# Spreading VectorE's second-part work over the slots of a hybrid decoder layer, mixing the short convolution's tiles with the gates, and taking the last two output tiles row tile by row tile

### Which function is being tuned?

```python
def reference(x, norm_g, w_in, gate_b, conv_a_w, conv_a_b, ln_a_g, ln_a_b, w_a_out,
              lam_q1, lam_k1, lam_q2, lam_k2, subln_g, w_b_out, conv_c_w, w_c_out, w_o, final_g):
    h = rmsnorm(x, norm_g[l])                       # x: (1, 2048, 1024) float32, one layer
    proj = h @ w_in[l]
    (a_val, a_gate, a_z, q, k, v, b_z, c_b, c_c, c_x, c_z, gates) = jnp.split(proj, SPLIT_IDX, axis=-1)
    u = a_val * jax.nn.sigmoid(a_gate)
    u = causal_depthwise_conv(u, conv_a_w[l]) + conv_a_b[l]            # 31 taps
    u = jax.nn.silu(layernorm(u, ln_a_g[l], ln_a_b[l]))
    y_a = (u * jax.nn.silu(a_z)) @ w_a_out[l]
    o = diff_attention(qh, kh, vh, lam)             # 4 heads, (softmax(q1 k1) - lam softmax(q2 k2)) v, causal
    o = rmsnorm(o, subln_g[l], SUBLN_EPS) * (1.0 - lam_init)
    y_b = (o * jax.nn.silu(b_z)) @ w_b_out[l]
    yc = c_b * causal_depthwise_conv(c_c * c_x, conv_c_w[l])           # short convolution, 3 taps
    y_c = (yc * jax.nn.silu(c_z)) @ w_c_out[l]
    g = jax.nn.sigmoid(gates + gate_b[l]).reshape(b, s, N_BRANCH, D_MODEL)
    merged = g[:, :, 0] * y_a + g[:, :, 1] * y_b + g[:, :, 2] * y_c
    x = x + merged @ w_o[l]
    return rmsnorm(x, final_g)
```

### Which lines change?

The list OWN is reordered from the third gate on: the sixteen tiles of the short convolution (cc, cx, cb, cz of each head), which stood in one block between the gates ga and gb, are set among the gates. VECTOR_LOS names the weight tiles of the second part whose low parts VectorE makes; all others go to GpSimd. For tiles 12 to 79, VectorE had 29 (19, 22, 25 to 30, 47 to 54, and the odd ones from 55) and now has 20. The tables of lags are shifted; the partial results of attention are added up by a table of their own (ADD_LAGS) instead of in the slot of the matmuls with the values; the selection of queries and four steps of the layer normalisation are moved by some slots, with its last product split in two. A semaphore wait ahead of a head's last product with the values asks for two freed parts instead of three. The last two tiles of the output projection are done for row tile 0 first, then for row tile 1. In the diff, lags and names ending in AT count slots.

```diff
@@ -107,9 +107,12 @@
 OWN = ([(kind, h) for h in range(H) for kind in ("ag", "av")]
        + [("az", h) for h in range(H)]
        + [("q", 0), ("bz", 0), ("q", 1), ("bz", 1), ("ga", 0), ("q", 2), ("bz", 2), ("ga", 1), ("q", 3), ("bz", 3)]
-       + [("ga", m) for m in range(2, M_OUT)]
-       + [(kind, h) for h in range(H) for kind in ("cc", "cx", "cb", "cz")]
-       + [("gb", m) for m in range(M_OUT)])
+       + [("ga", m) for m in range(2, 5)]
+       + [("cc", 0), ("cx", 0), ("ga", 5), ("cb", 0), ("ga", 6), ("cz", 0)]
+       + [("cc", 1), ("cx", 1), ("ga", 7), ("cb", 1), ("gb", 0), ("cz", 1)]
+       + [("cc", 2), ("cx", 2), ("gb", 1), ("cb", 2), ("gb", 2), ("cz", 2)]
+       + [("cc", 3), ("cx", 3), ("gb", 3), ("cb", 3), ("gb", 4), ("cz", 3)]
+       + [("gb", m) for m in range(5, M_OUT)])
 MIX_AT = len(OWN)
 YB_AT = MIX_AT + 2 * M_OUT
 FIN_AT = YB_AT + M_OUT // 2
@@ -135,7 +138,8 @@
 
 
 
-POOL_TO = YB_AT - AHEAD
+
+VECTOR_LOS = (12, 15, 21, 22, 25, 27, 33, 43, 51, 55, 63, 65, 67, 69, 74, 75, 76, 77, 78, 79)
 POOL_PARTS = 4
 
 
@@ -144,11 +148,7 @@
     s = w - KV_TILES
     if s < 0:
         return s % 2 == 0
-    if s < FIRST + AHEAD or s >= POOL_TO:
-        return s < POOL_TO or s % 2 == 0
-    if s - 3 >= MIX_AT:
-        return s % 2 != 1
-    return OWN[s - 3][0] not in ("ga", "gb")
+    return s not in VECTOR_LOS
 
 
 def lo_handed_over(w):
@@ -198,21 +198,25 @@
 HEAD_END = [UNIT_SLOT[HEAD_UNITS * h + HEAD_UNITS - 1] for h in range(H)]
 
 SUM_LAG = 1
-SCALE_LAGS = ((1, 3, 5, 6, 7),) * (H - 2) + ((1, 3, 4, 5, 6), (1, 1, 1, 2, 3))
-COMB_LAGS = ((2, 4, 6, 7, 8),) * (H - 2) + ((2, 4, 5, 6, 7), (2, 2, 2, 3, 4))
-TURN_LAGS = ((4, 6, 8, 9, 10),) * (H - 2) + ((4, 6, 7, 8, 9), (3, 4, 5, 6, 7))
-PV_LAGS = ((6, 8, 10, 11, 12),) * (H - 2) + ((6, 8, 9, 10, 11), (4, 5, 6, 7, 8))
-O_LAGS = tuple(lags[-1] for lags in PV_LAGS)
-SELECT_AT = [FIRST + 3] + [UNIT_SLOT[HEAD_UNITS * h + 3] for h in range(H - 1)]
+SCALE_LAGS = ((2, 4, 6, 8, 10), (2, 4, 6, 7, 8), (2, 4, 5, 6, 7), (1, 1, 2, 3, 4))
+COMB_LAGS = ((3, 5, 7, 9, 11), (3, 5, 7, 8, 9), (3, 5, 6, 7, 8), (2, 2, 3, 4, 5))
+TURN_LAGS = ((4, 6, 8, 10, 12), (4, 6, 8, 9, 10), (4, 6, 7, 8, 9), (3, 4, 5, 6, 7))
+PV_LAGS = ((6, 8, 10, 12, 14), (6, 8, 10, 11, 12), (6, 8, 9, 10, 11), (4, 5, 6, 7, 8))
+ADD_LAGS = ((6, 9, 11, 13, 15), (6, 9, 11, 12, 13), (6, 8, 9, 10, 11), (4, 5, 6, 7, 8))
+O_LAGS = tuple(lags[-1] for lags in ADD_LAGS)
+SELECT_AT = [FIRST + 3] + [UNIT_SLOT[HEAD_UNITS * h + 3] + 3 for h in range(H - 1)]
+SELECTED_AT = SELECT_AT[:1] + [s + 1 for s in SELECT_AT[1:]]
 
 CONV_FROM = TICK["own", 1] + 2
 CONV_TO = len(PART1) - 4
 LN_SUM_AT = FIRST
 LN_MEAN_AT = LN_SUM_AT + 2
-LN_VAR_AT = LN_SUM_AT + 5
+LN_SQSUM_AT = LN_SUM_AT + 5
+LN_VAR_AT = LN_SUM_AT + 7
 LN_SPREAD_AT = LN_SUM_AT + 9
-LN_TANH_AT = LN_SUM_AT + 12
-LN_PROD_AT = LN_SUM_AT + 15
+LN_TANH_AT = LN_SUM_AT + 11
+LN_PROD_AT = LN_SUM_AT + 14
+LN_PROD2_AT = LN_SUM_AT + 17
 ZA_AT = LN_SUM_AT + 19
 RES_AT = 70
 
@@ -449,6 +453,7 @@
         conv_done, ln_sum, ln_sq, ln_sqsum, ln_var, ln_pow, ln_n, ln_tanh, zaf_ready, za_hi, za_lo = (
             sem("conv_done"), sem("ln_sum"), sem("ln_sq"), sem("ln_sqsum"), sem("ln_var"),
             sem("ln_pow"), sem("ln_n"), sem("ln_tanh"), sem("zaf_ready"), sem("za_hi"), sem("za_lo"))
+        ln_widened = sem("ln_widened")
         acc_ready, merged_ready, mt_hi, mt_lo = sem("acc_ready"), sem("merged_ready"), sem("mt_hi"), sem("mt_lo")
         fin_done, fin_tile, row_added, rsq_done, rvar_ready, rpow_done, row_ready = (
             sem("fin_done"), sem("fin_tile"), sem("row_added"), sem("rsq_done"), sem("rvar_ready"),
@@ -794,7 +799,7 @@
                     wait(pe, ob_free, PARTS_O * (h - 1) + 3)
                 if i in (1, 2, 4):
 
-                    wait(pe, ob_free, PARTS_O * h + {1: 0, 2: 1, 4: 3}[i])
+                    wait(pe, ob_free, PARTS_O * h + {1: 0, 2: 1, 4: 2}[i])
                 if i < HEAD_UNITS - 1:
                     pe.wait_ge(v_loaded[first // CHUNK], 16 * (h + 1))
                 names = UNIT_QUERIES[i]
@@ -845,12 +850,12 @@
                     mm = pe.transpose(LN_SUMS[:, t * P:(t + 1) * P], lnst[:, 4, t:t + 1].to_broadcast([P, P]), identf[:, :])
                 mm.then_inc(ln_summed, 1)
 
-            def final_tile(i):
+            def final_tile(i, tiles):
                 W = split_slot(KV_TILES + FIN_AT + i)
                 if i == 0:
                     pe.wait_ge(exp_done, UNITS)
                 pe.wait_ge(mt_lo, i + 1)
-                for t in range(NT):
+                for t in tiles:
                     rows = slice(t * P, (t + 1) * P)
                     if i < KT - 1:
                         order = [(ml, wl_, half) for ml, wl_ in ((0, 0), (0, 1), (1, 0)) for half in range(2)]
@@ -862,7 +867,7 @@
                                        start=(i == 0 and ml == 0 and wl_ == 0), stop=(i == KT - 1 and ml == 1))
                         if i == KT - 1 and ml == 1:
                             mm.then_inc(fin_done, 1)
-                if i < KT - 1:
+                if i < KT - 2:
                     mm.then_inc(fin_tile, 1)
 
             pe.wait_ge(const_pool, 5)
@@ -908,9 +913,16 @@
                         pe.wait_ge(zb_lo, H)
                     for i in range(2):
                         y_group(GROUP["yb", 2 * (s - YB_AT) + i], s, ZB, i * KB * P)
-                else:
+                elif s < SLOTS - 2:
                     weight_ready(KV_TILES + s)
-                    final_tile(s - FIN_AT)
+                    final_tile(s - FIN_AT, range(NT))
+                elif s == SLOTS - 2:
+
+                    for t in range(NT):
+                        for i in (KT - 2, KT - 1):
+                            if t == 0:
+                                weight_ready(KV_TILES + FIN_AT + i)
+                            final_tile(i, (t,))
                 if s == LN_MEAN_AT - 1:
                     ln_mean_group()
                 if s == LN_VAR_AT - 1:
@@ -1139,7 +1151,7 @@
                     o_square(h)
                 for h in o_stage_at(s, 5):
                     zb_hi_head(h)
-                for h, i in of_head_at(s, PV_LAGS):
+                for h, i in of_head_at(s, ADD_LAGS):
                     if i > 0:
                         o_copy(h, i - 1)
                 for k in units_at(s):
@@ -1587,8 +1599,11 @@
 
             def ln_product():
                 dve.wait_ge(ln_tanh, 1)
-                step(dve.scalar_tensor_tensor(out=UC[:, :, :], in0=AS, scalar=1.0, in1=UC[:, :, :],
-                                              op0=ALU.add, op1=ALU.mult))
+                dve.scalar_tensor_tensor(out=UC[:, :, :], in0=AS, scalar=1.0, in1=UC[:, :, :],
+                                         op0=ALU.add, op1=ALU.mult).then_inc(ln_widened, 1)
+
+            def ln_gated():
+                dve.wait_ge(ln_widened, 1)
                 dve.scalar_tensor_tensor(out=UC[:, :, :], in0=UC[:, :, :], scalar=0.25, in1=SZA[:, :, :],
                                          op0=ALU.mult, op1=ALU.mult).then_inc(zaf_ready, 1)
 
@@ -1727,8 +1742,8 @@
                     o_clamp(h)
                 for h in o_stage_at(s, 2):
                     o_var(h)
-                if s in SELECT_AT:
-                    early_selected(SELECT_AT.index(s))
+                if s in SELECTED_AT:
+                    early_selected(SELECTED_AT.index(s))
                 if s <= MIX_AT and OWN[s - 1][0] == "cx":
                     short_taps(OWN[s - 1][1])
                 if s == LN_SUM_AT:
@@ -1736,7 +1751,7 @@
                     dve.tensor_reduce(ACCS[:, 0, :], UC[:, :, :].rearrange("p h n -> p n h"), AX.X, ALU.add).then_inc(ln_sum, 1)
                 if s == LN_MEAN_AT:
                     ln_center()
-                if s == LN_VAR_AT - 2:
+                if s == LN_SQSUM_AT:
                     dve.wait_ge(ln_sq, 1)
                     dve.tensor_reduce(ACCS[:, 0, :], AS.rearrange("p h n -> p n h"), AX.X, ALU.add).then_inc(ln_sqsum, 1)
                 if s == LN_VAR_AT:
@@ -1747,6 +1762,8 @@
                     ln_apply()
                 if s == LN_PROD_AT:
                     ln_product()
+                if s == LN_PROD2_AT:
+                    ln_gated()
                 for u in TAPS.get(len(PART1) + s - FIRST, ()):
                     conv_tap(*u)
                 if YB_AT <= s < FIN_AT:
```

### What does the profiler show before the change?

How to read it: one execution, slowest core, us unless ns; L and a number is a source line. 1 busy time by engine, 2 the same in 40 slices (tenths; PEclk the granted TensorE clock), 3 DMA queues, 4 the chain that set the end, 5 groups by cost and what they waited for, 6 DMA issues and landing times.

```text
span 515.6 us, 9043 instructions; the slowest of 8 cores (508.1 to 515.6 us)
## 1 busy us (share of the span) xinstructions
PE 471.7 (91%) x3338; PEld 443.3 (86%) x3338; DVE 333.8 (65%) x740; ACT 241.6 (47%) x468; POOL 195.1 (38%) x267
## 2 busy tenths in 40 slices
PE   0699999999999999999978699999979998999994
PEld 0688899998989899998977699899979998999973
DVE  0846447667676777643444578878878788755945
ACT  3644223333222423313746587748647756444442
POOL 3450403214040323024834403969850122546550
PEclk9999999999999999999989999999999999999997
DMA  8999885775949477434899666766855554444722
GB/s 227 336 256 262 238 202 170 154 235 138 248 95 228 131 181 229 123 83 123 195 277 299 168 208 203 283 187 204 289 189 197 185 183 142 146 163 163 283 86 81
DMA packets 43302, 100.40 MB, mean 195 GB/s; under 512 B 4031, under 2 KB 20799, under 8 KB 43259
## 3 DMA queue, kind: packets, MB, share of 16 engines
q1 hardware_dynamic: 43259, 99.83, 65.4%
HBM read 81.99 MB, written 17.83 MB: 194 GB/s over the span
## 4 chain that ended last, share of the span: by engine, by line
PE 63%; DVE 13%; DMA 8%; ACT 7%; POOL 4%; issue 4%; SPq 1%; DVEq 0%; ACTq 0%; POOLq 0%
PE PJ L727 17%; PE PJ L703 17%; PE PJ L716 16%; DMA Wraw<-w_stream 6%; PE PJ L745 5%; POOL Wp L1186 2%; DMA PB<-x_t 2%; PE SC L861 2%; ACT PB L1047 2%; POOL WKV L1186 1%; DVE negm L1447 1%; DVE Wp L1269 1%; ACT WKV L935 1%; PE TB L782 1%; ACT Wp L935 1%
## 5 line engine op out<-in xcount | busy, mean ns | idle before, releaser
L1186 POOL TENSOR_TENSOR Wp<-Wraw,Wp 128x256 fp32r<-128x256 f32 x148 | 111.9, 788 | 133.5 <-ACT Wp L935 133.4
L727 PE MATMUL PJ<-hT,Wp 128*128 128x256 f32 (+2 forms) x1032 | 137.3, 291 | 1.9 <-POOL Wp L1186 1.2
L727 PEld LDWEIGHTS PJ<-hT,Wp 128*128 128x128 f32 x1032 | 133.1, 191 | 3.5 <-POOL Wp L1186 1.4
L703 PE MATMUL PJ<-hT,WKV 128*128 128x256 f32 x768 | 94.3, 284 | 6.4 <-DVE hT L1330 4.7
L703 PEld LDWEIGHTS PJ<-hT,WKV 128*128 128x128 f32 x768 | 93.1, 191 | 7.6 <-issue 5.5
L716 PE MATMUL PJ<-WKV,hT 128*128 128x512 f32 x384 | 91.2, 396 | 0.0
L716 PEld LDWEIGHTS PJ<-WKV,hT 128*128 128x128 f32 x384 | 71.6, 188 | 16.1
L935 ACT ACTIVATE Wp<-Wraw 128x1024 fp32r<-128x1024 f32 x57 | 60.3, 1057 | 19.9 <-PE PJ L745 9.3
L1186 POOL TENSOR_TENSOR WKV<-Wraw,WKV 128x256 fp32r<-128x256 f32 x64 | 49.2, 800 | 35.6 <-ACT WKV L935 35.6
L727 PE MATMUL PJ<-hT,WKV 128*128 128x256 f32 (+1 forms) x408 | 54.4, 291 | 2.0 <-POOL WKV L1186 2.0
L727 PEld LDWEIGHTS PJ<-hT,WKV 128*128 128x128 f32 x408 | 51.7, 194 | 2.4 <-POOL WKV L1186 2.4
(11 more groups left out here) (190 smaller groups left out, 624.1 us busy)
## 6 DMA issues: line engine op xcount, KB each, us to landing
Wraw<-w_stream SPq DMA_DIRECT2D x84, 512.0 KB, 5.1
PB<-x_rows SPq DMA_DIRECT2D x18, 512.0 KB, 8.9
PB<-x_t SPq DMA_DIRECT2D x16, 512.0 KB, 11.1
keys<-GT SPq DMA_DIRECT2D x64, 128.0 KB, 3.3
values<-PB SPq DMA_DIRECT2D x16, 512.0 KB, 4.9
WKV<-keys SPq DMA_DIRECT2D x16, 512.0 KB, 7.5
WKV<-values SPq DMA_DIRECT2D x16, 512.0 KB, 6.7
out<-PB SPq DMA_DIRECT2D x4, 256.0 KB, 2.1
```

Of the source, the lines that this page charges most:

```text
L703: mm = pe.matmul(pj(r)[:, 0:HALF], WKV[:, h, 1 if q == 2 else 0, k * P:(k + 1) * P], token_blocks(hT[:, 1 if q == 1 else 0, k, :], f), sta ...
L727: mm = pe.matmul(pj(r)[:, 0:NT * n], W[:, 1 if q == 2 else 0, k * P:(k + 1) * P], own_tokens(hT[:, 1 if q == 1 else 0, k, :], n), start=(k ...
L1186: a = pool.tensor_tensor(split_slot(w)[:, 1, cols_], raw(w)[:, cols_], split_slot(w)[:, 0, cols_].bitcast(F32), ALU.subtract)
```

### How fast was the old version?

| | |
|---|---|
| median of 3 runs | 517.36 us |
| profiled execution, its own time | 517.66 us |
| its span (slowest core, core 2) | 515.6 us |
| spans of the 8 cores | 508.1 to 515.6 us |
| TensorE matmul busy | 471.7 us (91%) |
| VectorE busy | 333.8 us (65%) |
| ScalarE busy | 241.6 us (47%) |
| GpSimd busy | 195.1 us (38%) |

### What was expected?

TensorE was taken to set the pace in the second part; about 60% of 8.8 us of its waits, 5.3 us, would come back, new small waits taking the rest: 517.4 - 5.3 = 512 us, range 506 to 519.

### Faster or slower?

The kernel now needs 4.1% more time.

The changed kernel takes 538.55 us (median of 4 runs, 538.41 to 538.85): 1.0407 times the kernel before, interval 1.0386 to 1.0429. The forecast was 512 us, so it missed in direction too. The profiled execution has a span of 536.7 us on its slowest core, 21.1 us longer than before.

What follows compares the result with a forecast made beforehand.

Steps and rivals of the forecast that it cites:

- combined probabilities: Second part: TensorE's wait of 2.1 us for these, from VectorE's in-order work, was among the 8.8 us to shrink.
- later lags: Second part: with gates between short-convolution tiles and a later reduction consumer, act on 8.8 us of waits; about 60% back.
- low parts of turned probabilities: Second part: TensorE's wait of 4.0 us for these, from VectorE's in-order work, was among the 8.8 us to shrink.
- the layer normalisation's reduction: Second part: TensorE's wait of 2.7 us for it was among the 8.8 us to shrink, its consumer coming two slots later.
- The wait for exponentials: Stretch after 250 us with long weight loads: 4.6 us of TensorE waits, mostly staying because the change moves no load.
- 11.4 us of weight tiles off VectorE: Second part: nine tiles at 1.27 us go from VectorE to GpSimd, taking 11.4 us off VectorE.
- the last two output tiles: Kernel's end: first row's additions come earlier, but the second row's still follow the last matmul; about nothing gained.
- The rival that was named: Tiles 56 to 62, 70 to 73: GpSimd's 3.15 us a tile makes TensorE wait 0.5 us each; 520 us; slower 0.15.
- The nine tiles themselves: Second part: nine tiles, four pieces of 0.788 us each, add 28 us to GpSimd, which mostly waits for ScalarE there.

### Why was the prediction wrong?

**The main cause.** The change moves the scaling and combining of the attention units one slot closer to their turning. For heads 0 to 2 one slot instead of two lies between VectorE's combine and TensorE's transposition, and VectorE's in-order program doesn't get there in one slot. TensorE then waited 18.3 + 1.4 us for combined probabilities instead of 2.1 us. In all it was idle 10.6 us more from 236 us on, and its matmuls took 10.5 us more, at a lower granted clock. With scaling and combining alone put back by a slot, the changed kernel took 515.93 us, 0.9939 times the kernel before (0.9910 to 0.9967); with that shift alone made in the kernel before, it took 536.04 us, 1.0337 times (1.0295 to 1.0379). With scaling and combining as late as in the change, but turning a slot later too for heads 0 to 2, it took 519.75 us, 1.0002 times (0.9973 to 1.0030).

**The step that failed.** The forecast of 512 us was a sum of TensorE's waits. It took "later lags" as relief for three of them, 8.8 us together: for the low parts of turned probabilities, for the layer normalisation's reduction and for combined probabilities. So it looked at each table of lags against its old self. What counts is the difference between two tables, the turning's lag less the combining's: two slots for heads 0 to 2 before, one after. The wait for combined probabilities, which the sum had among those that shrink, rose from 2.1 to 19.7 us.

The trace before showed what that distance was worth. These are the first three combines of head 0 on VectorE in the kernel before, then the transpositions that need them on TensorE (start us, duration us, engine, line, operation):

```profile
307.23 0.75 DVE L1505 SCALAR_TENSOR_TENSOR PB<-PB,sc 128x512 f32<-128x512 f32 x1
...
315.41 0.88 DVE L1505 SCALAR_TENSOR_TENSOR PB<-PB,sc 128x256 f32<-128x256 f32 x2
...
320.43 1.28 DVE L1505 SCALAR_TENSOR_TENSOR PB<-PB,sc 128x512 f32<-128x512 f32 x1
```

```profile
308.89 0.60 PE L782 MATMUL TB<-identf,PB 128*128 128x128 f32 x4
...
316.35 0.66 PE L782 MATMUL TB<-identf,PB 128*128 128x128 f32 x4
...
324.46 0.60 PE L782 MATMUL TB<-identf,PB 128*128 128x128 f32 x4
```

The combines end at 307.98, 316.29 and 321.71 us: 0.91, 0.06 and 2.75 us ahead of use. These three transpositions are two slots apart, so a slot here is 3.7 to 4.1 us ((316.35 - 308.89) / 2 and (324.46 - 316.35) / 2). A move by a slot takes some 3.7 to 4.1 us away from margins of 0.06 to 2.75 us, so waits had to be expected there, and this could be read before the change was run. It does not foretell each single wait: in the changed kernel all three transpositions waited (1.36, 0.65 and 0.90 us), but with the shift alone in the kernel before only the first did (2.73 us), and the next two kept margins of 1.0 and 1.2 us, probably because a wait holds up TensorE's own next slots too. The small wait for combined probabilities, 2.1 us, was not a sign of ease but of a distance just large enough.

**What fills VectorE's slot.** The longest of the new waits, in the changed kernel, VectorE first, then TensorE:

```profile
342.58 0.41 DVE L1399 TENSOR_TENSOR Y<-Y,PJ 128x256 f32<-128x256 f32 x1
344.51 0.29 DVE L1535 TENSOR_TENSOR UA<-UA,OS 128x128 f32<-128x128 f32 x1 [1.53 <-ACT UA L1089]
344.84 1.12 DVE L1544 SCALAR_TENSOR_TENSOR OT<-UA,masks,OT 128x128 f32<-128x128 f32 x2
345.88 0.76 DVE L1496 TENSOR_TENSOR wl<-wexp,lsum 128x10 f32<-128x10 f32 x2
...
347.70 0.48 DVE L1517 SCALAR_TENSOR_TENSOR PB<-PB,sc 128x256 f32<-128x256 f32 x1
```

```profile
348.25 0.44 PE L787 MATMUL TB<-identf,PB 128*128 128x128 f32 x2 [3.02 <-DVE PB L1517]
```

The combine itself takes 0.48 us. ScalarE had scaled its input by 343.30 us (the scaling began at 342.81 us and took 0.49 us). Ahead of the combine stand, in program order, 1.53 us of waiting for ScalarE's copy of a partial result, its addition, and a chain of small operations for the next head's scale factors (345.88 to 347.70 us). The Trainium skill (Perfetto Trace Analysis, Per-engine timelines) says that VectorE, ScalarE and GpSimd take their instructions strictly first in, first out; the trace agrees for VectorE, as the combine, whose input was ready at 343.30 us, starts only behind the 1.53 us wait and the chain, at 347.70 us. With scaling and combining a slot earlier and all else as changed, the same unit's combine started at 337.86 us and its transposition at 339.24 us, with no wait. Scaling and combining were moved together in every run, so what later scaling alone costs is not shown; in the changed kernel VectorE waited for scaling ahead of one combine, 2.1 us.

**The clock doubles the loss.** After that 3.02 us of idling TensorE's granted clock fell. These are windows of the changed kernel (window in us, its length, busy time and instruction count of TensorE, of its weight loads, VectorE, ScalarE and GpSimd, then granted clock, DMA share, GB/s):

```profile
340.00:345.00 5.00, 5.00 (x44) 5.00 (x42) 3.30 (x13) 3.30 (x10) 3.22 (x5) 1.00 0.99 274
345.00:348.20 3.20, 0.23 (x2) 0.02 (x1) 3.02 (x12) 1.00 (x3) 2.23 (x4) 1.00 0.58 218
348.20:350.00 1.80, 1.75 (x6) 1.46 (x7) 0.42 (x1) 1.28 (x2) 0.00 (x0) 0.65 0.80 289
350.00:352.00 2.00, 2.00 (x11) 1.96 (x10) 1.72 (x2) 0.51 (x2) 1.87 (x3) 0.50 0.17 60
352.00:356.00 4.00, 4.00 (x34) 4.00 (x34) 1.83 (x4) 2.57 (x7) 1.90 (x2) 0.98 0.52 149
```

From 350 to 352 us it is 0.50, the 1.2 GHz level of 2.4, though TensorE is busy throughout; from 352 to 356 us it is back at 0.98. Score matmuls of 512 columns start 0.43 us apart just before 350 us (348.76, 349.19, 349.61) and 0.23 us apart in the same kernel at the full clock (328.48, 328.71). The Trainium skill (TensorE: Matmul & The Clock Gate, Part 1) says that the throttled clock is the default and activity lifts it; the trace agrees in that the low stretch follows the idle one and the clock rises again while TensorE works.

The stretch of attention, 300 to 470 us, in the kernel before and then in the changed one:

```profile
300.00:470.00 170.00, 162.83 (x1320) 159.36 (x1319) 133.90 (x275) 106.84 (x227) 81.54 (x106) 1.00 0.60 199
300.00:470.00 170.00, 149.88 (x1135) 144.71 (x1134) 116.04 (x238) 100.39 (x214) 106.40 (x138) 0.95 0.54 177
```

The granted clock was 1.00 there before and 0.95 in the changed kernel. Not every wait did this: behind waits of 1.58 us (at 337.40 us) and 1.85 us (at 407.49 us) it stayed at 1.00, behind others of 1.81 us (at 388.40 us), 2.62 us (at 434.41 us) and 3.02 us it fell to 0.50. Ahead of attention the clock fell at places in both kernels; behind the 3.5 us wait of the layer normalisation in the changed one it was 0.55 from 281.2 to 288 us.

Over the second part TensorE's busy time grows with the waits and falls with them: 252.5 us before and 263.0 after; 260.9 with the later scaling and combining alone, 253.5 with them undone in the changed kernel. The prediction counted waits only, at one for one. In the changed kernel 10.6 us of new idling came with 10.5 us of slower matmuls. That is no fixed rate: with the old order of tiles in the changed kernel 18.8 us of waits for combined probabilities came with 257.6 us of busy time, 5.1 us more than before.

**What it had right.** A gain is there without the later scaling and combining, but a smaller one: 0.6%, 3.2 us of some 517, where 5.3 us were forecast. In that kernel the 4.0 us for low parts of turned probabilities are gone, and the wait for combined probabilities is 1.1 us instead of 2.1. The wait for exponentials, which the prediction counted as mostly staying, fell too, from 4.6 to 2.0 us in the one execution of each that was profiled, so part of this gain may have come by a way that it had not counted.

**Two more terms that it misread.** It took the layer normalisation's reduction to gain from a consumer two slots later. The diff moves the reduction itself two slots later as well, so their distance stays one slot. The wait at that place went all the same, but the 2.7 us came back as 3.5 us in the changed kernel (3.1 us with scaling and combining put back) at the matmuls that spread the scale: VectorE's last step before them now lies two slots later (LN_VAR_AT + 1), they themselves do not (LN_SPREAD_AT - 1), so a distance of two slots became none. That is the same mistake at another pair of tables; no run puts it back alone. It also counted 11.4 us of weight tiles off VectorE. The tiles left, but VectorE's busy time from 236 us on fell only from 192.7 to 190.1 us, as its other instructions, the same in number, took longer: the combines of 512 columns 1.05 us on average instead of 0.91. Why they did is not shown.

**The end of the kernel.** Taking the last two output tiles row tile by row tile gave nothing at the end, as expected: from the start of the last row addition, right behind the last matmul, to the end of the span it is 7.6 us before (508.04 to 515.6) and 7.7 after (529.05 to 536.7).

**The rival that was named.** The prediction's way to a slower kernel was that GpSimd, with nine more weight tiles, makes TensorE wait for each of eleven tiles (56 to 62 and 70 to 73), 5.5 us in all. It did not: TensorE waited 4.1 us for GpSimd's weight tiles in the changed kernel, 4.0 us with scaling and combining put back, 3.8 us with the old list of VectorE's tiles, against 3.2 us before. In the changed kernel the last of these waits ended at 295.82 us, far ahead of the eleven slots. The nine tiles themselves cost GpSimd what was forecast, 28.0 us (134.0 to 162.0). The chance of 0.15 for slower came with that rival alone, so the kernel became slower by a way that no chance stood for.

### What carries over to other kernels?

When a change shifts a schedule, take the differences between the tables of producer and consumer, not the tables: read from the trace how long the producer's result lay ready before its use, and compare that margin with what the shift takes away. An engine that works in program order can be 62% busy and still deliver late, since what stands ahead of the result in its program, another engine's wait included, counts in full. On TensorE, a new wait can cost more than its own length where the granted clock drops behind it; here the slower matmuls added as much again (10.5 us beside 10.6 us of idling).

### What did the runs show of the hardware?

Single waits of 1.8 to 3.5 us between dense stretches of matmuls were enough here to halve TensorE's granted clock for some microseconds afterwards: behind a wait of 3.02 us it was 0.50 from 350 to 352 us. Other waits, one of 1.85 us among them, left it at 1.00. The prediction had not counted this. TensorE's matmuls from 236 us on took 10.5 us more, half of the 21.1 us of loss. Busy time times one minus the granted clock, summed over half-microsecond windows from 236 to 506 us, gives an estimate of 3.4 us lost to the lower clock in the kernel before and 13.0 us in the changed one: 9.6 of the 10.5 us.
